# A two-layer fp32 encoder trunk with eight experts: who loads the expert rows, and the order of the last expert's work

## The chip, the cores and the metric

The kernel runs on one core of one Trainium2 chip. The metric is the device time of one execution in microseconds (us), the median of several runs; lower is better. One further execution was taken with the hardware profiler, and all rows and spans below come from it.

## The reference, cut to what matters

Two layers work on 256 tokens of width 1024, in float32. Each layer norms the tokens, mixes them through four gated branches, adds a cross attention, and ends in a feed-forward part. In the second layer that part is a mixture of eight experts, and the change touches this part alone:

```
logits = h @ router                            # 256 tokens x 8 experts
w      = softmax(two largest logits per token)
for e in range(8):
    g, u = split(h @ w_gu[e])                  # 1024 -> 2 x 2816
    y   += combine[:, e] * ((silu(g) * u) @ w_down[e])   # 2816 -> 1024
x = x + y
```

## The kernel before, in words

**Three-part products.** A product in fp32 quality is made of three matmuls in a rounded format: high part by high part, low by high, high by low (`product`, L563 to L567). Each tile of weights arrives from memory in a raw buffer; ScalarE (ACT) rounds it to its high part `w_hi` (L1131), VectorE (DVE) subtracts this from the raw tile to get the low part `w_lo` (L1515), and only then TensorE (PE) may use the tile.

**Items.** The expert part works through items. An item is one expert with up to 128 of the tokens that chose it, so there are 8 items here (16 if an expert had more than 128 tokens). Each item streams 70 tiles of weights, which the program numbers m = 0 to 69: for each of three blocks of hidden columns (1024, 1024 and 768 wide) 8 gate tiles (`E_G`, into the PSUM banks A0 and A1), 8 up tiles (`E_U`, into G0 and G1), and down tiles (`E_D`), which add up in A2 and A3. The down tiles of a block stand one block later in the stream; those of the last block (6 tiles) stand in the next item, behind its first block. The last item has no next one, so its stream goes on to m = 75: m = 62 to 69 are the down tiles of the middle block (the "second down product"), and m = 70 to 75 those of the last block (the "last down product"). A gate or up tile costs PE six matmuls (two of each three over 512 columns and, in the last block, 256 columns), a down tile six over 512 columns.

**Rings and the order of the work.** 14 raw buffers, 7 pairs of `w_hi` and `w_lo`. SyncE (SP) issues the load of tile m as soon as DVE has split tile m - 14 (L428); ACT splits tile m when PE has used tile m - 7. Every engine's list is written out by hand: `e_split_to(i, m)` splits all tiles below m, and `ahead_of(m)` splits up to four tiles past m before the engine turns to other work. That other work is, per block: ACT's silu of the gates (L1425) and DVE's product with the up part (`e_act`, L1956); PE transposes `e_act` into the banks T0 and T1 (L1013), ACT rounds it to `e_aT_hi` (L1416), and DVE makes `e_aT_lo` (L1944); these are what the down product multiplies.

**The expert rows.** Item 0's tokens are picked by matmuls (`gather_first`). For all further items DVE numbers the rows (`number_rows`, in item 0 behind the splits up to m = 30), GpSimd (POOL) scatters the normed tokens into a memory table `e_rows` by four indirect transfers (L543, semaphore `e_rows_out`), and SP loads one item's 128 rows into `e_row` (L441, L444) from inside its weight stream, between the up tiles and the first down tiles of the middle block. L440 makes SP wait there for all four scatters. PE transposes `e_row` (`turn_rows`, L971) near the end of the item before the one that needs it.

**The outputs.** ACT copies A2 and A3 to `y_made` (L1431), POOL stores that to the table `y_rows` (L550). After item 6 POOL gathers the token rows of all items before the last back into `y_back` by four indirect transfers (L556), and DVE adds them to the residual `xs` (`add_back`, L1983: four operations over 128x1024, each waiting for the one before). In the last item they stand inside its third block, in two pairs. The last item's own output doesn't go through memory: ACT rounds A2 and A3 to `ye_hi` (L1436), DVE makes `ye_lo` (L1990), PE scatters by matmuls with the transposed selection (L1087), DVE adds with the weights of the tokens (L2057), and SP stores the output (L484).

Of the kernel before, what the change touches and what calls it, by code (L numbers as in the profile page):

```python
# [124 lines left out]
def trunk(nc, consts, x, mem, positions, norm_mix_g, w_in, conv_w, conv_b, conv_ln_g, conv_ln_b, pool_w,  # L125
# [3 lines left out]
    with ctx:  # L129
# [207 lines left out]
        def _(sp):  # L337
# [96 lines left out]
                for t in range(E_BLOCKS[b][1] // P):  # L434
                    e_load(i, m0 + t, dn(E_BLOCKS[b][0] // P + t))

            def e_load_rows(i):

                if isinstance(i, int):
                    sp.wait_ge(S("e_rows_out"), 16 * 2 * TT)  # L440
                    sp.dma_start(e_row[:], e_rows[i]).then_inc(S("e_row_in"), 16)  # L441
                else:
                    sp.wait_ge(S("gathered"), 2 * i)
                    sp.dma_start(e_row[:], e_rows[bass.ds(i, 1)].rearrange("a p n -> (a p) n")).then_inc(S("e_row_in"), 16)  # L444

            def e_load_item(i, gu, dn, dn_before, following=None):

                for b, (c0, width) in enumerate(E_BLOCKS):
                    for at, half0 in ((E_G[b], 0), (E_U[b], D_FF)):
                        if b == 0 and dn_before is None:  # L450
                            at += E_SKIP
                        for k in range(KT):
                            e_load(i, at + k, gu(k, half0 + c0, width), width)
                    if b == 1 and following is not None:
                        e_load_rows(following)
                    if b:
                        e_load_down(i, E_D[b - 1], b - 1, dn)
                    elif dn_before is not None:
                        e_load_down(i, E_D[2], 2, dn_before)
# [10 lines left out]
            e_load_item(0, lambda k, c0, width: gu_e[0, k, :, c0:c0 + width], lambda j: dn_e[0, j], None, 1)  # L470
            sp.wait_ge(S("items"), 1)
            items = sp.snap(NE + sp.value_load(more_items[0:1, 0:1], min_val=0, max_val=NE))
            with sp.Fori(1, items - 1) as i:
                e = sp.snap(i & (NE - 1))
                before = sp.snap((i + (NE - 1)) & (NE - 1))
                e_load_item(i, gu_of(e), dn_of(e), dn_of(before), sp.snap(i + 1))
            e_load_item(sp.snap(items - 1), gu_of(NE - 1), dn_of(NE - 1), dn_of(NE - 2))
# [11 lines left out]
        def _(pool):  # L489
# [51 lines left out]
            for j in range(2):  # L541
                for tt in range(TT):
                    pool.indirect_dma_start(e_rows.rearrange("i s n -> (i s) n"),  # L543
                                            bass.IndirectOffsetOnAxis(row_no[:, 0, tt, j:j + 1], 0),
                                            xn[:, tt, :], None).then_inc(S("e_rows_out"), 16)
            pool.wait_ge(S("items"), 1)
            items = pool.snap(NE + pool.value_load(more_items[0:1, 0:1], min_val=0, max_val=NE))
            with pool.Fori(0, items - 1) as i:
                pool.wait_ge(S("y_made"), 2 * i + 2)
                pool.dma_start(y_rows[bass.ds(i, 1)].rearrange("a p n -> (a p) n"), y_made[:]).then_inc(S("y_stored"), 16)  # L550
# [11 lines left out]
        def _(pe):  # L562
# [451 lines left out]
                    if c in (3, tiles - 1):  # L1014
                        mm.then_inc(S("e_actT"), 1)

            def e_down(i, m0, b, i_at):

                g = 3 * i + b
                for t in range(E_BLOCKS[b][1] // P):  # L1020
                    if t % 4 == 0:
                        pe.wait_ge(S("e_aT_hi"), 2 * g + t // 4 + 1)
                        pe.wait_ge(S("e_aT_lo"), 2 * g + t // 4 + 1)
                    e_have(i_at, m0 + t)
                    wh, wl = e_whi[e_slot(m0 + t)], e_wlo[e_slot(m0 + t)]
                    for nb in range(2):
                        sl = slice(nb * 512, nb * 512 + 512)
                        mm = product(A[2 + nb][:], e_aT_hi[:, t, :], e_aT_lo[:, t, :], wh[:, sl], wl[:, sl],
                                     b == 0 and t == 0, b == 2 and t == E_BLOCKS[2][1] // P - 1)
                    mm.then_inc(used, 1)  # L1030

            def item(i, first=False, last=False):
                for b in range(3):
                    g_at, u_at = (x[b] + (E_SKIP if first and b == 0 else 0) for x in (E_G, E_U))
                    for k in range(KT):
                        if b == 0 and k % 4 == 0:
                            pe.wait_ge(S("eT_hi"), 2 * i + k // 4 + 1)
                            pe.wait_ge(S("eT_lo"), 2 * i + k // 4 + 1)
                        if k == 0 and not (first and b == 0):
                            pe.wait_ge(S("e_silu"), 6 * i + 2 * b)  # L1040
                        e_wide(i, g_at + k, b, k, A[:2])
                        if k == 3 and b:
                            if b == 2 and last:
                                pe.wait_ge(S("selT_out"), 1)
                            e_transposed(i, b - 1)
                        elif k == 3 and not first:
                            e_transposed(i - 1, 2)
                    for k in range(KT):
                        if k == 0 and not (first and b == 0):
                            pe.wait_ge(S("e_act"), 6 * i + 2 * b)  # L1050
                        e_wide(i, u_at + k, b, k, G)
                    if b == 0:
                        if not first:
                            e_down(i - 1, E_D[2], 2, i)
                    elif b == 1:
                        if not first:
                            pe.wait_ge(S("y_made"), 2 * i)
                        if last:
                            turn_selection(i)
                        e_down(i, E_D[0], 0, i)  # L1060
                    else:
                        if not last:
                            pe.wait_ge(S("e_aT_lo"), 6 * i + 4)
                            turn_rows(i + 1)
                        e_down(i, E_D[1], 1, i)

            pe.wait_ge(S("xn_hi"), TT)
            pe.wait_ge(S("xn_lo0"), 1)
# [6 lines left out]
                item(i)  # L1075
            last = pe.snap(items - 1)
            item(last, last=True)
            e_transposed(last, 2)
            e_down(last, 0, 2, items)

            pe.wait_ge(S("selT_out"), 1)
            for nb in range(2):
# [10 lines left out]
        def _(act_e):  # L1093
# [318 lines left out]
            def e_round(i, b):  # L1412
                for j in range(2):
                    c1 = min(4 * j + 4, E_BLOCKS[b][1] // P)
                    act_e.wait_ge(S("e_actT"), 2 * (3 * i + b) + j + 1)
                    nc.scalar.activation(e_aT_hi[:, 4 * j:c1, :].rearrange("p c t -> p (c t)"), T[j][:, 0:(c1 - 4 * j) * P],  # L1416
                                         ACT.Copy).then_inc(S("e_aT_hi"), 1)

            def e_gates(i, b, m):
# [13 lines left out]
            def round_outputs(i):  # L1433
                act_e.wait_ge(S("y_stored"), 16 * i + 16)
                for nb in range(2):
                    nc.scalar.activation(ye_hi[:, nb * 512:nb * 512 + 512], A[2 + nb][:], ACT.Copy).then_inc(S("ye_hi"), 1)  # L1436

            def item(i, first=False, last=False):
# [8 lines left out]
                for b in range(3):  # L1447
# [10 lines left out]
                    if b == 1 and last:  # L1458
                        ahead_of(E_D[0])
                        act_e.wait_ge(S("selT"), 1)  # L1460
                        nc.scalar.activation(selT[:], T[0][:, 0:2 * P], ACT.Copy).then_inc(S("selT_out"), 1)
                ahead_of(E_D[1])
                if not last:
                    round_gathered(i + 1)
                e_split_to(i, end)

# [8 lines left out]
            e_nxt[0] = E_LEAD  # L1475
            last = act_e.snap(items - 1)
            item(last, last=True)
            e_round(last, 2)
            act_e.wait_ge(used, e_count(items, 5))
            round_outputs(last)  # L1480


        @block.vector
        def _(dve):
# [455 lines left out]
            def e_rest(i, b):  # L1940
                for j in range(2):
                    c1 = min(4 * j + 4, E_BLOCKS[b][1] // P)
                    dve.wait_ge(S("e_aT_hi"), 2 * (3 * i + b) + j + 1)
                    v.tensor_tensor(e_aT_lo[:, 4 * j:c1, :].rearrange("p c t -> p (c t)"), T[j][:, 0:(c1 - 4 * j) * P],  # L1944
                                    e_aT_hi[:, 4 * j:c1, :].rearrange("p c t -> p (c t)").bitcast(F32),
                                    ALU.subtract).then_inc(S("e_aT_lo"), 1)

            def e_products(i, b, m):
# [43 lines left out]
            def item(i, first=False, last=False):  # L1992
# [8 lines left out]
                for b in range(3):  # L2001
# [3 lines left out]
                        e_rest(i, b - 1)  # L2005
                    if b == 1 and first:
                        number_rows()
                    if b == 2 and last:
                        for tt in range(TT):
                            ahead_of(E_U[2] + 1 + 4 * tt)  # L2010
                            add_back(tt)
                    ahead_of(done)
                    e_products(i, b, done)
                    if b == 0 and not first:
                        ahead_of(E_D[2] + 5)
                    if b == 0 and last:
                        select(i)
                ahead_of(E_D[1])
                if not last:
                    rest_gathered(i + 1)  # L2020
                e_split_to(i, end)

# [25 lines left out]
            e_nxt[0] = E_LEAD  # L2048
            last = dve.snap(items - 1)
            item(last, last=True)  # L2050
            e_rest(last, 2)
            rest_outputs(last)
            for nb in range(2):
                sl = slice(nb * 512, nb * 512 + 512)
# [26 lines left out]
```

## Time and profile before

| | us |
|---|---|
| median of 3 runs | 1557.87 (1557.05 to 1569.24) |
| the profiled execution, its own time | 1556.73 |
| its span in the trace | 1555.0 |
| PE busy | 1498.3 (96% of the span) |
| DVE busy | 1168.2 (75%) |
| ACT busy | 1010.5 (65%) |
| GpSimd busy | 77.1 (5%) |
| the 16 DMA engines | 427.89 MB moved, mean 275 GB/s |

The span runs from the first to the last instruction of the trace; the profiled execution's own time is 1.7 us longer. The expert part begins near 761 us and takes the second half of the span. Matmuls overlap, so a busy PE may still run at its lower clock; the granted clock is shown as a share of full speed (2.4 GHz is 1.00).

### The profile page before, as it was taken

How to read it: one execution, taken by the hardware profiler on the slowest of the kernel's cores; microseconds unless marked ns; L12 is line 12 of the kernel's file. 1: busy time of each engine (PE TensorE's matmuls, PEld its weight loads, DVE VectorE, ACT ScalarE, POOL GpSimd, SP SyncE). 2: the span in 40 equal slices, each digit the busy share in tenths (PEclk: the TensorE clock that was granted, in tenths of full speed). 3: DMA queues.
4: the chain of work that ended last, by engine and by line, in shares of the span. 5: the costliest groups of instructions: out<-in, count | busy, mean ns of one | idle time of the engine just before them, and what ended most of it. 6: DMA issues, size and time to landing. Idle time of an engine off the chain costs nothing.

```text
span 1555.0 us, 22408 instructions
## 1 busy us (share of the span) xinstructions
PE 1498.3 (96%) x7109; PEld 1220.1 (78%) x7109; DVE 1168.2 (75%) x1397; ACT 1010.5 (65%) x1268; POOL 77.1 (5%) x90
## 2 busy tenths in 40 slices
PE   7999988999999999988989999999999999999997
PEld 6778778788887778778768888888888888888885
DVE  5577775655555577675779888888898888988886
ACT  6574645544445574645668778877787777877773
POOL 2000030011100000030010000000000000000100
PEclk9999999999999999999999999999999999999999
DMA  9445452698864445455559999989999899999991
GB/s 314 159 150 175 157 168 82 209 344 310 310 192 151 147 148 178 152 178 184 166 217 405 409 402 357 405 321 410 367 362 402 330 410 347 387 383 381 387 381 68
DMA packets 168478, 427.89 MB, mean 275 GB/s; under 512 B 17424, under 2 KB 46304, under 8 KB 168256
## 3 DMA queue, kind: packets, MB, share of 16 engines
q1 hardware_dynamic: 160752, 400.85, 70.8%
q0 software_dynamic: 7632, 25.96, 4.4%
q8 instruction: 39, 0.64, 0.2%
q14 instruction: 55, 0.45, 0.1%
HBM read 402.62 MB, written 24.12 MB: 274 GB/s over the span
## 4 chain that ended last, share of the span: by engine, by line
PE 87%; DVE 6%; ACT 3%; issue 2%; DMA 1%; POOL 1%; SPq 0%; DVEq 0%; POOLq 0%; ACTq 0%
PE G L565 15%; PE G L567 15%; PE G L566 15%; PE A L565 12%; PE A L567 12%; PE A L566 12%; DVE w_lo L1503 1%; DVE w_lo L1515 1%; PE T L1013 1%; PE A L602 1%; ACT w_hi L1113 1%; PE T L621 1%; PE T L860 0%; ACT prob L1326 0%; DVE gates L1778 0%
## 5 line engine op out<-in xcount | busy, mean ns | idle before, releaser
L1503 DVE TENSOR_TENSOR w_lo<-raw,w_hi 128x1024 fp32r<-128x1024 f32 x218 | 269.0, 1247 | 133.9 <-ACT w_hi L1113 133.0
L1113 ACT ACTIVATE w_hi<-raw 128x1024 fp32r<-128x1024 f32 x218 | 226.8, 1058 | 189.0 <-PE G L567 149.8
L1515 DVE TENSOR_TENSOR w_lo<-raw,w_hi 128x1024 fp32r<-128x1024 f32 (+1 forms) x240 | 266.6, 1160 | 19.2 <-ACT w_hi L1131 18.9
L565 PE MATMUL G<-w_hi,hT_hi 128*128 128x512 f32 x656 | 267.3, 408 | 10.0 <-DVE w_lo L1503 4.2
L567 PE MATMUL G<-w_lo,hT_hi 128*128 128x512 f32 x656 | 261.7, 399 | 0.0
L566 PE MATMUL G<-w_hi,hT_lo 128*128 128x512 f32 x656 | 261.3, 398 | 0.0
L1131 ACT ACTIVATE w_hi<-raw 128x1024 fp32r<-128x1024 f32 (+1 forms) x240 | 232.8, 1009 | 37.1 <-PE A L567 32.2
L1515 DVE TENSOR_TENSOR w_lo<-spare_m,w_hi 128x1024 fp32r<-128x1024 f32 (+1 forms) x160 | 182.0, 1155 | 1.0 <-ACT w_hi L1131 0.2
L1131 ACT ACTIVATE w_hi<-spare_m 128x1024 fp32r<-128x1024 f32 (+1 forms) x160 | 156.8, 1004 | 12.7 <-PE A L567 11.0
L565 PEld LDWEIGHTS G<-w_hi,hT_hi 128*128 128x128 f32 x656 | 124.8, 190 | 44.4 <-issue 8.1
L565 PE MATMUL A<-w_hi,e_aT_hi 128*128 128x512 f32 x352 | 141.8, 403 | 10.9 <-DVE w_lo L1515 7.5
L567 PEld LDWEIGHTS G<-w_lo,hT_hi 128*128 128x128 f32 x656 | 124.8, 190 | 31.0
L566 PEld LDWEIGHTS G<-w_hi,hT_lo 128*128 128x128 f32 x656 | 125.0, 191 | 28.7 <-issue 0.5
L565 PE MATMUL A<-w_hi,eT_hi 128*128 128x512 f32 (+1 forms) x384 | 146.1, 380 | 0.0
L565 PE MATMUL G<-w_hi,eT_hi 128*128 128x512 f32 (+1 forms) x384 | 144.3, 376 | 0.9 <-DVE w_lo L1515 0.9
L566 PE MATMUL G<-w_hi,eT_lo 128*128 128x512 f32 (+1 forms) x384 | 144.4, 376 | 0.0
L567 PE MATMUL A<-w_lo,eT_hi 128*128 128x512 f32 (+1 forms) x384 | 144.3, 376 | 0.0
L567 PE MATMUL G<-w_lo,eT_hi 128*128 128x512 f32 (+1 forms) x384 | 144.2, 376 | 0.0
L566 PE MATMUL A<-w_hi,eT_lo 128*128 128x512 f32 (+1 forms) x384 | 144.2, 376 | 0.0
L567 PE MATMUL A<-w_lo,e_aT_hi 128*128 128x512 f32 x352 | 141.2, 401 | 0.0
L566 PE MATMUL A<-w_hi,e_aT_lo 128*128 128x512 f32 x352 | 140.9, 400 | 0.0
L1515 DVE TENSOR_TENSOR w_lo<-spare_h,w_hi 128x1024 fp32r<-128x1024 f32 (+1 forms) x80 | 91.4, 1169 | 8.3 <-ACT w_hi L1131 7.4
(401 smaller groups left out, 2265.5 us busy)
## 6 DMA issues: line engine op xcount, KB each, us to landing
raw<-in_moe_w_gu SPq DMA_DIRECT2D x114, 512.0 KB, 7.6
spare_m<-in_moe_w_gu SPq DMA_DIRECT2D x71, 512.0 KB, 7.7
raw<-in_moe_w_down SPq DMA_DIRECT2D x70, 512.0 KB, 7.4
raw<-in_w_gate SPq DMA_DIRECT2D x128, 256.0 KB, 3.2
spare_m<-in_moe_w_down SPq DMA_DIRECT2D x49, 512.0 KB, 8.3
raw<-in_ffn_w_gu SPq DMA_DIRECT2D x88, 256.0 KB, 3.9
raw<-in_moe_w_gu SPq DMA_DIRECT2D x56, 384.0 KB, 5.6
raw<-in_w_in SPq DMA_DIRECT2D x80, 256.0 KB, 4.4
```

Of the source, the lines that this page charges most:

```text
L565: pe.matmul(dst, a_hi, b_hi, start=first, stop=False)
L566: pe.matmul(dst, a_lo, b_hi, start=False, stop=False)
L567: return pe.matmul(dst, a_hi, b_lo, start=False, stop=last)
L602: mm = pe.transpose(TB[b][:, (kt % 2) * 256 + tt * P:(kt % 2) * 256 + tt * P + P], src[:, tt, kt * P:kt * P + P], ident)
L621: mm = pe.transpose(dst[:, c * SEQ + tt * P:c * SEQ + tt * P + P], src(tt, slice(c * P, c * P + P)), ident)
L1013: mm = pe.transpose(T[c // 4][:, (c % 4) * P:(c % 4) * P + P], e_act[:, c * P:c * P + P], ident)
L1113: nc.scalar.activation(w_hi[slot(k)][:], buffer[:], ACT.Copy).then_inc(hi_ready, 1)
L1131: nc.scalar.activation(e_whi[j][:, 0:width], e_raw[e_raw_slot(m)][:, 0:width], ACT.Copy).then_inc(hi_ready, 1)
L1503: v.tensor_tensor(w_lo[slot(k)][:], buffer[:], w_hi[slot(k)][:].bitcast(F32), ALU.subtract).then_inc(lo_ready, 1)
L1515: v.tensor_tensor(e_wlo[j][:, cols], e_raw[e_raw_slot(m)][:, cols], e_whi[j][:, cols].bitcast(F32), ALU.subtract).then_inc(lo_ready, 1)
```

## The change

1. SP no longer loads the expert rows. POOL does: right behind its scatters it waits for `e_rows_out` and loads item 1's rows, and in its loop, behind the store of item i's output, it waits for `gathered` and loads item i + 2's. SP's last item moves into its loop. The waits themselves are the same, on another engine.
2. `add_back` leaves the third block of the last item and stands behind DVE's last split (m = 75).
3. In the last item PE transposes the last block's `e_act` ahead of the fifth tile (m = 66) of the second down product, where it stood behind that product before. ACT and DVE turn it behind their split of m = 69, where it stood behind m = 75, and write it to `eT_hi` and `eT_lo`, which nobody reads any more by then.
4. The last down product runs one half of the output columns after the other: all six tiles for A2, then all six for A3, with one signal (`last_made`) behind each half. ACT rounds each half at its signal.

```
             def e_load_item(i, gu, dn, dn_before):
...
-                    if b == 1 and following is not None:
-                        e_load_rows(following)
...
+            pool.wait_ge(S("e_rows_out"), 16 * 2 * TT)
+            pool.dma_start(e_row[:], e_rows[1]).then_inc(S("e_row_in"), 16)
+            with pool.Fori(0, items - 2) as i:
+                store_outputs(i)
+                pool.wait_ge(S("gathered"), 2 * i + 4)
+                pool.dma_start(e_row[:], e_rows[bass.ds(i + 2, 1)].rearrange("a p n -> (a p) n")).then_inc(S("e_row_in"), 16)
+            store_outputs(pool.snap(items - 2))
...
             def e_down(i, m0, b, i_at, then_turn=False):
...
                 for t in range(E_BLOCKS[b][1] // P):
+                    if t == 4 and then_turn:
+                        e_transposed(i, 2)
...
-            e_transposed(last, 2)
-            e_down(last, 0, 2, items)
+            tiles = E_BLOCKS[2][1] // P
+            for nb in range(2):
+                sl = slice(nb * 512, nb * 512 + 512)
+                for t in range(tiles):
+                    if nb == 0 and t % 4 == 0:
+                        pe.wait_ge(S("e_aT_hi"), 6 * last + t // 4 + 5)
+                        pe.wait_ge(S("e_aT_lo"), 6 * last + t // 4 + 5)
+                    if nb == 0:
+                        e_have(items, t)
...
+                    mm = product(A[2 + nb][:], eT_hi[:, t, :], eT_lo[:, t, :], wh[:, sl], wl[:, sl], False, t == tiles - 1)
+                mm.then_inc(S("last_made"), 1)
...
             def round_outputs(i):
                 act_e.wait_ge(S("y_stored"), 16 * i + 16)
                 for nb in range(2):
+                    act_e.wait_ge(S("last_made"), nb + 1)
...
-                    if b == 2 and last:
-                        for tt in range(TT):
-                            ahead_of(E_U[2] + 1 + 4 * tt)
-                            add_back(tt)
...
-                ahead_of(E_D[1])
-                if not last:
+                ahead_of(E_D[1] + 3 * last)
+                if last:
+                    e_rest(i, 2, eT_lo, eT_hi)
+                else:
                     rest_gathered(i + 1)
                 e_split_to(i, end)
...
-            e_rest(last, 2)
+            for tt in range(TT):
+                add_back(tt)
             rest_outputs(last)
```

SP's list in item 0, at the end of the middle block's up tiles: the row load stands between the last up tile and the first down tile before.

```order
 L431 DMA raw4<-in_moe_w_gu 128x1024
 L431 DMA raw5<-in_moe_w_gu 128x1024
-L441 DMA e_row<-e_rows 128x1024
 L431 DMA spare0<-in_moe_w_down 128x1024
 L431 DMA spare_m1<-in_moe_w_down 128x1024
```

The four `raw` loads and the down loads now follow each other with nothing between. POOL's list from the scatters on, now (L538 is the store of an item's output, L543 and L547 are the row loads):

```order
L531 DMA e_rows<-xn,row_no 2048x1024 x4
L541 TENSOR_LOAD more_items
L541 ISA x2
L543 DMA e_row<-e_rows 128x1024
L544 UNCONDITIONAL_BRANCH
L544 ISA
L538 ISA
L538 DMA y_rows<-y_made 128x1024
L546 REGISTER_ALU
L547 ISA
L547 DMA e_row<-e_rows 128x1024
```

Before, the scatters were followed by the loop with the store alone. DVE's list in the last item, before, from the second pair of `add_back` (L1983) to the turned activations (`e_aT_lo`); what is left out are further splits, their address registers and the first half of `e_act`:

```order
L1983 SCALAR_TENSOR_TENSOR xs<-y_back,row,xs 128x1024 x2
L1514 REGISTER_ALU
L1515 TENSOR_TENSOR w_lo<-raw,w_hi 128x1024
...
L1956 TENSOR_TENSOR e_act<-e_silu,G 128x256
L1514 REGISTER_ALU
L1515 TENSOR_TENSOR w_lo<-spare,w_hi 128x1024
...
L1515 TENSOR_TENSOR w_lo<-spare_m,w_hi 128x1024
L1944 TENSOR_TENSOR e_aT_lo<-T,e_aT_hi 128x512
L1944 TENSOR_TENSOR e_aT_lo<-T,e_aT_hi 128x256
L1990 TENSOR_TENSOR ye_lo<-A,ye_hi 128x512 x2
```

And now, from the product `e_act` on (L1526 is the split, L1955 the turned activations, L1994 `add_back`):

```order
L1967 TENSOR_TENSOR e_act<-e_silu,G 128x256
...
L1526 TENSOR_TENSOR w_lo<-spare_m,w_hi 128x1024
L1955 TENSOR_TENSOR eT_lo<-T,eT_hi 128x512
L1955 TENSOR_TENSOR eT_lo<-T,eT_hi 128x256
L1525 REGISTER_ALU
L1526 TENSOR_TENSOR w_lo<-spare_m,w_hi 128x1024
...
L1526 TENSOR_TENSOR w_lo<-spare_m,w_hi 128x1024
L1994 SCALAR_TENSOR_TENSOR xs<-y_back,row,xs 128x1024 x4
L2001 TENSOR_TENSOR ye_lo<-A,ye_hi 128x512 x2
```

The turned activations move six splits forward, and the four additions move from the third block to the place right ahead of `ye_lo`. DVE's list holds the same operations as before.

## Rows read from the trace of the kernel before

**Rows 1.** The waits of PE over the span: us in total, times, longest.

```profile
PE A L565 <- DVE w_lo L1515: 7.5, 2, 5.6
...
PE A L565 <- DVE e_aT_lo L1944: 3.4, 1, 3.4
...
PE G L565 <- DVE w_lo L1515: 0.9, 1, 0.9
```

**Rows 2.** Stretches of the expert part: length, busy time by engine, PEclk, DMA, GB/s.

```profile
810.00:820.00 10.00, 4.37 (x13) 3.20 (x12) 4.57 (x4) 4.91 (x5) 0.00 (x0) 0.70 0.97 378
830.00:860.00 30.00, 30.00 (x163) 25.63 (x162) 27.75 (x30) 25.58 (x33) 0.00 (x0) 1.00 1.03 406
955.00:1051.00 96.00, 96.00 (x454) 78.92 (x453) 84.65 (x85) 73.74 (x87) 0.56 (x1) 1.00 0.97 372
1472.00:1489.00 17.00, 17.00 (x76) 13.65 (x75) 15.32 (x16) 14.03 (x17) 6.01 (x5) 1.00 1.02 398
```

**Rows 3.** SP's own list in item 0: start, us, what.

```profile
782.11 3.74 SPq L431 DMA_DIRECT2D raw<-in_moe_w_gu  x4
809.37 0.33 SPq L441 DMA_DIRECT2D e_row<-e_rows  x1
```

**Rows 4.** The chain that ended last, in order of time, around PE's stop.

```profile
805.01 4.35 DMA e_rows<-xn,row_no
...
809.74 4.34 DMA spare<-in_moe_w_down
...
815.19 1.24 DVE w_lo L1515
```

**Rows 5.** PE's timeline around that stop; nothing runs between the second and the third.

```profile
805.88 0.40 PE L565 MATMUL G<-w_hi,eT_hi 128*128 128x512 f32 x1
...
810.55 0.39 PE L567 MATMUL G<-w_lo,eT_hi 128*128 128x512 f32 x1
816.56 0.76 PE L565 MATMUL A<-w_hi,e_aT_hi 128*128 128x512 f32 x1 [5.63 <-DVE w_lo L1515]
...
820.91 0.39 PE L566 MATMUL A<-w_hi,e_aT_lo 128*128 128x512 f32 x1
```

**Rows 6.** DVE's timeline in item 0: the splits up to m = 37.

```profile
802.65 4.63 DVE L1515 TENSOR_TENSOR w_lo<-raw,w_hi 128x1024 fp32r<-128x1024 f32 x4
```

**Rows 7.** PE's timeline from the last up product to the end.

```profile
1508.49 0.40 PE L565 MATMUL G<-w_hi,eT_hi 128*128 128x512 f32 x1
...
1514.67 0.27 PE L567 MATMUL G<-w_lo,eT_hi 128*128 128x256 f32 x1
...
1532.92 0.82 PE L1013 MATMUL T<-cst,e_act 128*128 128x128 f32 x6
...
1546.91 0.39 PE L567 MATMUL A<-w_lo,e_aT_hi 128*128 128x512 f32 x1
```

**Rows 8.** DVE's timeline in the same stretch.

```profile
1512.15 2.60 DVE L1983 SCALAR_TENSOR_TENSOR xs<-y_back,row,xs 128x1024 f32<-128x1024 f32 x2
...
1536.17 1.02 DVE L1944 TENSOR_TENSOR e_aT_lo<-T,e_aT_hi 128x512 fp32r<-128x512 f32 x2
...
1548.05 1.29 DVE L1990 TENSOR_TENSOR ye_lo<-A,ye_hi 128x512 fp32r<-128x512 f32 x2 [10.86 <-ACT ye_hi L1436]
```

**Rows 9.** ACT's timeline: four splits in a row, and two turned activations.

```profile
1512.46 3.89 ACT L1131 ACTIVATE w_hi<-raw 128x1024 fp32r<-128x1024 f32 x4
...
1533.56 0.87 ACT L1416 ACTIVATE e_aT_hi<-T 128x512 fp32r<-128x512 f32 x2 [0.76 <-PE T L1013]
```

**Rows 10.** Transfers issued from 860 to 1500 us: count, size, median us to landing.

```profile
raw<-in_moe_w_gu SPq DMA_DIRECT2D x92, 512.0 KB, 7.8
...
y_rows<-y_made POOLq DMA_DIRECT2D x7, 512.0 KB, 7.1
...
y_back<-y_rows,row_no POOLq DMA_INDIRECT x4, 9.4
```

**Rows 11.** PE's first transposes of the loaded rows, in the chain.

```profile
847.60 0.87 PE T L971 x8
```

More of the change, by code:

```diff
@@ L435, in e_load_down, with e_load_item @@
                     e_load(i, m0 + t, dn(E_BLOCKS[b][0] // P + t))
[L437 to L446, printed above, removed]
+            def e_load_item(i, gu, dn, dn_before):
                 for b, (c0, width) in enumerate(E_BLOCKS):
@@ L468, in dn_of @@
                 return lambda j: dn_e[bass.ds(e, 1), j].rearrange("a p n -> (a p) n")
-            e_load_item(0, lambda k, c0, width: gu_e[0, k, :, c0:c0 + width], lambda j: dn_e[0, j], None, 1)
+            e_load_item(0, lambda k, c0, width: gu_e[0, k, :, c0:c0 + width], lambda j: dn_e[0, j], None)
             sp.wait_ge(S("items"), 1)
             items = sp.snap(NE + sp.value_load(more_items[0:1, 0:1], min_val=0, max_val=NE))
-            with sp.Fori(1, items - 1) as i:
+            with sp.Fori(1, items) as i:
                 e = sp.snap(i & (NE - 1))
                 before = sp.snap((i + (NE - 1)) & (NE - 1))
-                e_load_item(i, gu_of(e), dn_of(e), dn_of(before), sp.snap(i + 1))
-            e_load_item(sp.snap(items - 1), gu_of(NE - 1), dn_of(NE - 1), dn_of(NE - 2))
+                e_load_item(i, gu_of(e), dn_of(e), dn_of(before))
             for t in range(E_BLOCKS[2][1] // P):
@@ L545, in _, with store_outputs @@
                                             xn[:, tt, :], None).then_inc(S("e_rows_out"), 16)
+            def store_outputs(i):
+                pool.wait_ge(S("y_made"), 2 * i + 2)
+                pool.dma_start(y_rows[bass.ds(i, 1)].rearrange("a p n -> (a p) n"), y_made[:]).then_inc(S("y_stored"), 16)
             pool.wait_ge(S("items"), 1)
             items = pool.snap(NE + pool.value_load(more_items[0:1, 0:1], min_val=0, max_val=NE))
-            with pool.Fori(0, items - 1) as i:
-                pool.wait_ge(S("y_made"), 2 * i + 2)
-                pool.dma_start(y_rows[bass.ds(i, 1)].rearrange("a p n -> (a p) n"), y_made[:]).then_inc(S("y_stored"), 16)
+            pool.wait_ge(S("e_rows_out"), 16 * 2 * TT)
[5 more added lines that the diff above has]
+            store_outputs(pool.snap(items - 2))
             pool.wait_ge(S("y_stored"), 16 * items)
@@ L1015, in e_transposed, with e_down @@
                         mm.then_inc(S("e_actT"), 1)
-            def e_down(i, m0, b, i_at):
+            def e_down(i, m0, b, i_at, then_turn=False):
                 g = 3 * i + b
                 for t in range(E_BLOCKS[b][1] // P):
+                    if t == 4 and then_turn:
+                        e_transposed(i, 2)
                     if t % 4 == 0:
@@ L1064, in item @@
                             turn_rows(i + 1)
-                        e_down(i, E_D[1], 1, i)
+                        e_down(i, E_D[1], 1, i, then_turn=last)
             pe.wait_ge(S("xn_hi"), TT)
@@ L1077, in _ @@
             item(last, last=True)
-            e_transposed(last, 2)
-            e_down(last, 0, 2, items)
+            tiles = E_BLOCKS[2][1] // P
[7 more added lines that the diff above has]
+                        e_have(items, t)
+                    wh, wl = e_whi[e_slot(t)], e_wlo[e_slot(t)]
+                    mm = product(A[2 + nb][:], eT_hi[:, t, :], eT_lo[:, t, :], wh[:, sl], wl[:, sl], False, t == tiles - 1)
+                mm.then_inc(S("last_made"), 1)
             pe.wait_ge(S("selT_out"), 1)
@@ L1410, in round_gathered, with e_round @@
                                          ACT.Copy).then_inc(S("eT_hi"), 1)
-            def e_round(i, b):
+            def e_round(i, b, dst=e_aT_hi):
                 for j in range(2):
@@ L1415, in e_round @@
                     act_e.wait_ge(S("e_actT"), 2 * (3 * i + b) + j + 1)
-                    nc.scalar.activation(e_aT_hi[:, 4 * j:c1, :].rearrange("p c t -> p (c t)"), T[j][:, 0:(c1 - 4 * j) * P],
+                    nc.scalar.activation(dst[:, 4 * j:c1, :].rearrange("p c t -> p (c t)"), T[j][:, 0:(c1 - 4 * j) * P],
                                          ACT.Copy).then_inc(S("e_aT_hi"), 1)
@@ L1461, in item @@
                         nc.scalar.activation(selT[:], T[0][:, 0:2 * P], ACT.Copy).then_inc(S("selT_out"), 1)
-                ahead_of(E_D[1])
-                if not last:
+                ahead_of(E_D[1] + 3 * last)
+                if last:
+                    e_round(i, 2, eT_hi)
+                else:
                     round_gathered(i + 1)
@@ L1477, in _ @@
             item(last, last=True)
-            e_round(last, 2)
-            act_e.wait_ge(used, e_count(items, 5))
             round_outputs(last)
@@ L1938, in rest_gathered, with e_rest @@
                                     ALU.subtract).then_inc(S("eT_lo"), 1)
-            def e_rest(i, b):
+            def e_rest(i, b, dst=e_aT_lo, hi=e_aT_hi):
                 for j in range(2):
@@ L1943, in e_rest @@
                     dve.wait_ge(S("e_aT_hi"), 2 * (3 * i + b) + j + 1)
-                    v.tensor_tensor(e_aT_lo[:, 4 * j:c1, :].rearrange("p c t -> p (c t)"), T[j][:, 0:(c1 - 4 * j) * P],
-                                    e_aT_hi[:, 4 * j:c1, :].rearrange("p c t -> p (c t)").bitcast(F32),
+                    v.tensor_tensor(dst[:, 4 * j:c1, :].rearrange("p c t -> p (c t)"), T[j][:, 0:(c1 - 4 * j) * P],
+                                    hi[:, 4 * j:c1, :].rearrange("p c t -> p (c t)").bitcast(F32),
                                     ALU.subtract).then_inc(S("e_aT_lo"), 1)
@@ L2017, in item @@
                         select(i)
-                ahead_of(E_D[1])
-                if not last:
+                ahead_of(E_D[1] + 3 * last)
+                if last:
+                    e_rest(i, 2, eT_lo, eT_hi)
+                else:
                     rest_gathered(i + 1)
```

## The prediction

> **What bounds the kernel now.** I read the busy times first: PE is busy for 96% of the span, so a change gains only where it closes a gap of PE or shortens the end. The stretches say the same of the expert part: in 955 to 1051 us PE is busy 96.00 of 96.00 us at full clock, with DVE at 84.65, ACT at 73.74 and memory at 372 GB/s [rows 2]. Nothing can be won in such an item. The waits of PE then name the gaps [rows 1]: PE waits for DVE's split 7.5 us in two places, one of them 5.6 us, once 3.4 us for `e_aT_lo`, once 0.9 us for a split of an up tile. The 5.6 us stand in item 0, all the others in the last item. Behind such a gap PE pays twice: between 810 and 820 us the granted clock is 0.70 [rows 2], so part of it is at the lower of its two levels (1.2 GHz).
>
> **Item 0, cause.** SP's list shows the last weight load at 782.11 (a group of 3.74 us, so to 785.85) and then nothing until the row load at 809.37 [rows 3]: 23.5 us in which no weights are asked for. SP stands in L440, behind the four scatters. The chain confirms it: scatter until 809.36, first down tile issued at 809.74 and landed at 814.08, split by DVE from 815.19, and then PE [rows 4]. PE had used up its tiles at 810.8 [rows 5].
>
> **Item 0, what goes.** The row load leaves SP's list, so the load of m = 38 waits only for DVE's split of m = 24, long done, and the 14 buffers stay full. A matmul over 512 columns starts every 0.2335 us: 20 steps from 805.88 to 810.55 [rows 5]. The next one would start at 810.78 and starts at 816.56: 5.78 us. From there ten matmuls take until 820.91, 4.35 us where full clock needs 2.34: 2.01 us more. Sum **7.8 us**. What is late next: DVE. It ends the split of m = 37 at 807.28 [rows 6], takes 1.13 us per tile (4.63 us for four, the last with its tail), and would have m = 38 at 808.4 where PE wants it at 810.8. PE needs 6 x 0.2335 = 1.40 us per tile, so DVE's lead grows. ACT needs 0.95 (3.89 for four [rows 9]). No wait follows.
>
> **Item 0, what is added.** POOL now issues the row load once its scatters landed, at about the same 809 us; PE transposes the rows at 847.60 [rows 11], 7.8 us earlier now, so 839.8. Even at the 9.4 us of the gathers on POOL's queue, once for the scatters (issued by 807) and once for the load, it is there by 826. What gets worse is memory: the scatters (4 x 512 KB = 2.1 MB) and the load (0.5 MB) now meet the weight stream. Bounds: at the 406 GB/s that the core reached in 830 to 860 us [rows 2] the 2.6 MB are 6.4 us of transfer, so the weights come at most 6.4 us later; at best nothing. A load lands in 7.8 us [rows 10] and has 13 splits, some 18 us, before ACT wants it, so 7.8 + 6.4 = 14.2 us still fits. The nearest row is the four gathers into `y_back`, the same 2.1 MB beside the same stream: PE busy 17.00 of 17.00 us [rows 2]. I take **0**.
>
> **Items 1 to 6.** SP loses one issue (0.33 us [rows 3]) and an already fulfilled wait per item, POOL gains both. PE has no gap there, so 0. POOL's load waits behind the store of the output, which comes after tile 21 of the item; `turn_rows` comes after tile 61, 40 tiles of some 1.3 us later, so it has about 50 us.
>
> **Last item, PE.** From the start of the last up product, 1508.49, its work is: 8 up tiles at 1.05 us (six take from 1508.49 to 1514.79, the last matmul of the sixth starting at 1514.67 [rows 7]), 14 down tiles at 1.40, six transposes at some 0.6 (0.82 with their tail). That is 8.4 + 19.6 + 0.6 = 28.6 us, so PE could end at 1537.1; it ended at 1546.91 + 0.23 = 1547.1. The 10.0 us are the waits (0.9, 7.5 - 5.6 = 1.9, 3.4 [rows 1]), 6.2 in all, and 3.8 of lower clock and starting costs behind them. For one: the last 36 matmuls begin when `e_aT_lo` is nearly done, at 1537.1 [rows 8], and take until 1547.1, 10.0 us where 8.4 would do.
>
> Does the new order allow it? DVE: from 1512.15 on, its list up to 1537.19 is, with hardly a pause, two splits of 768 columns (0.87), ten of 1024 (1.13), `e_act` and `e_aT_lo` (1.0 each), four additions (2.60 a pair, 5.4 in all) [rows 8]. Without the additions in front it has m = 60 at 1513.0 (PE wants it at 1514.8), m = 65 at 1518.4 (1521.1), `e_act` at 1519.4 (transposes at 1522.5), m = 69 at 1524.0 (1527.3), the turned activations at 1525.0 (1528.7, as the two ACT operations take 0.87 [rows 9] behind the transposes, until 1523.9). Then six splits until 1531.8. The last down product now takes a tile in three matmuls, 0.70 us, from 1528.7 on: it wants m = 70 to 75 at 1528.7, 1529.4, ... 1532.2, and DVE delivers from 1526.1 in steps of 1.13 to 1531.8. The margin shrinks from 2.6 to 0.4 us, and holds. ACT splits m = 75 last, behind PE's use of m = 68 (1527.3), by 1529.8: in time.
>
> **Last item, the end.** DVE then does its four additions, 1531.8 to 1537.2. The half A2 is complete at 1532.9 and rounded; `ye_lo` can start the moment DVE is free, at 1537.2. Before, DVE had finished the same list at 1537.19 and then idled 10.86 us until `ye_lo` at 1548.05 [rows 8]. The list holds the same operations, so this idle time is what the end can gain; scatter, addition and store behind `ye_lo` keep their order. **10.8 us.** PE and DVE come out within 0.2 us of each other, so a delay on either side shows in the time at once. Bounds: nothing (PE waits as before) to 12 (if DVE saves its small pauses too); I take 10.8, the row of the idle time.
>
> **Sum.** 7.8 + 10.8 = 18.6 us. The profiled execution's own time is 1556.73 (span 1555.0), which gives 1538.1. The median of the runs is 1557.87, 1.1 above it; I put the median after at **1538.5 us**, 1.2% faster. A measurement of this kernel tells about 1% (15.6 us, so 1542.3) from no change.
>
> **Rivals.**
> - *The scatters push the stream back.* If indirect writes hurt the stream more than the gathers did, the weights come later than the 18 us allow, and PE stops in item 0 as before: of the first term 0 to 4 us remain, time 1542.5 to 1546. For: DMA share is 0.97 to 1.03 in every item, so there is little room; if memory bound the stream as it is, closing SP's gap would give nothing at all, 1545.9. Against: the gathers did no harm, and memory gave 406 GB/s over 30 us where the items take 372 [rows 2].
> The Trainium skill's page "DMA: Bandwidth & Descriptors" (Specifications) puts the memory limit of a core near 358 GB/s, which would make this the likeliest case. The 406 GB/s contradict that figure here.
> - *The last down product starves.* The 0.4 us margin is gone if turned activations or splits come 1 to 2 us later; PE then stops within it, and the lower clock adds 1.6 us. Or DVE's additions end later. The end gives 7 instead of 10.8: 1542.3.
> - *Slower: the row load on POOL's queue.* Per item the store of the output and the row load, 1 MB, now come from one queue at one moment beside the stream, instead of two moments apart. At 406 GB/s that is 2.6 us of transfer, below the 10 us that a load has to spare. If, unlike that, it stalled PE in each of seven items by d, each would cost d + 2 us with the lower clock. From d = 0.7 on (7 x 2.7 = 18.9) the gain is gone; at d = 1.5 the time is 1538.1 + 24.5 = 1562.6. Against: the same 1 MB moves in each item before, and PE waits in none of them [rows 2].
> - *The row load itself is late.* GpSimd writes the descriptors of its transfers itself, and would have to be held up by over 13 us in item 0, some 45 us later. The store of the output shows no such thing: 7.1 us to landing while DVE is busy at 88% [rows 10, 2]. Price per us of delay beyond that: 1 us, plus 2 for the clock; at 2 us in item 0 alone 1542.
> The Trainium skill's page "SBUF — State Buffer" (the "DVE blocks DMA" trap) says that a transfer issued from GpSimd can wait for its descriptors while DVE holds the port that they share, and advises to issue from SP or ScalarE. It speaks for this last rival, and against the change; the 7.1 us don't bear it out for this operation of DVE.
> - *The load of m = 38 was held by something else*, and the first term is 0: excluded by [rows 4], but for 1 in 100.
>
> **How the numbers follow.** Forecast 0.73, its own range 1536 to 1541.5; scatters 0.09; starving end 0.12; the slower rival 0.03; the late row load 0.02; the last 0.01. The range 1535 to 1546 leaves out the slow rival and a tenth of the others. Faster by over 1%: the forecast, nearly all, 0.71, and a half of the starving end, 0.06: 0.77. Slower by over 1% needs the slow rival at its dearest with other losses: 0.03. The rest, 0.20, is within 1%.
>
> **What would show it.** Right: SP's list has no gap at 786 us; PE's waits hold no entry of 5.6 us, and the clock in item 0 stays 1.00; the two waits in the third block and the 3.4 us for the turned activations are gone; DVE is busy from 1504 to 1529 of the new span and `ye_lo` follows the additions with no idle time. Wrong: a wait of ACT for a transfer near 815 us (first rival), a wait of PE in the last down product (second), waits that repeat each 95.6 us (third), a wait of PE before `turn_rows` (fourth).

## The result and the profile after

| | before | after |
|---|---|---|
| median of the first comparison, 5 runs each | 1562.63 us (1557.05 to 1569.24) | 1546.12 us (1543.62 to 1547.13) |
| ratio | | 0.9894, interval 0.9865 to 0.9924 |
| profiled execution, span | 1555.0 us | 1544.5 us |
| all runs of this study | median 1563.3, 68 runs | median 1546.2, 17 runs |

The kernel is 1.1% faster. Its median is 7.6 us above the forecast of 1538.5 us and 0.1 us above the upper end of the range, 1546.0. Yet what the prediction says of the two places comes out.

**Item 0.** SP's own list of the kernel after (start, us, what), to be read beside [rows 3]: the down loads follow the `raw` loads with no gap.

```profile
790.40 3.74 SPq L431 DMA_DIRECT2D raw<-in_moe_w_gu  x4
794.95 0.33 SPq L431 DMA_DIRECT2D spare<-in_moe_w_down  x1
796.08 0.33 SPq L431 DMA_DIRECT2D spare_m<-in_moe_w_down  x1
```

The waits of PE from 740 us to the end (total, times, longest), beside [rows 1]:

```profile
PE T L959 <- DVE lg L1923: 0.9, 1, 0.9
PE G L563 <- DVE oT_lo L1849: 0.9, 1, 0.9
PE A L1097 <- ACT ye_hi L1447: 0.6, 1, 0.6
PE T L979 <- DVE sel L1940: 0.3, 1, 0.3
```

The waits of 5.6, 1.9, 3.4 and 0.9 us are gone. From the first products of the experts to the end only the 0.6 us are left, and they stand at the last output's scatter by matmuls, where PE waited 1.6 us before.

**The end.** DVE's timeline of the last item, beside [rows 8]:

```profile
1524.40 1.02 DVE L1955 TENSOR_TENSOR eT_lo<-T,eT_hi 128x512 fp32r<-128x512 f32 x2
...
1531.17 1.22 DVE L1526 TENSOR_TENSOR w_lo<-spare_m,w_hi 128x1024 fp32r<-128x1024 f32 x1
1532.30 5.24 DVE L1994 SCALAR_TENSOR_TENSOR xs<-y_back,row,xs 128x1024 f32<-128x1024 f32 x4
1537.58 0.69 DVE L2001 TENSOR_TENSOR ye_lo<-A,ye_hi 128x512 fp32r<-128x512 f32 x1
1538.45 0.69 DVE L2001 TENSOR_TENSOR ye_lo<-A,ye_hi 128x512 fp32r<-128x512 f32 x1 [0.18 <-ACT ye_hi L1447]
```

`ye_lo` follows the additions at once; the 10.86 us of idle time are gone. ACT had the first half rounded long before. The additions end at 1537.54, and PE starts the last matmul of the last down product just before:

```profile
1537.39 0.40 PE L565 MATMUL A<-w_lo,eT_hi 128*128 128x512 f32 x1
```

**Where the rest is.** POOL's timeline (the first scatter, the row load for item 1, the first store), after:

```profile
807.40 1.12 POOL L531 DMA_INDIRECT e_rows<-xn,row_no  x1 [47.03 <-DVE row_no L1988]
...
822.49 0.60 POOL L543 DMA_DIRECT2D e_row<-e_rows  x1 [7.22 <-DMA e_rows<-xn,row_no]
893.47 0.56 POOL L538 DMA_DIRECT2D y_rows<-y_made  x1 [70.39 <-ACT y_made L1441]
```

And before:

```profile
799.11 1.12 POOL L543 DMA_INDIRECT e_rows<-xn,row_no  x1 [42.50 <-DVE row_no L1977]
...
892.98 0.59 POOL L550 DMA_DIRECT2D y_rows<-y_made  x1 [86.01 <-ACT y_made L1431]
```

The first scatter starts 8.3 us later than before, though nothing ahead of it was changed. From there the trace gives two clean distances. To the first store: 93.9 us before, 86.1 after, 7.8 less. To the end of the span: 1555.0 - 799.11 = 755.9 before, 1544.5 - 807.40 = 737.1 after, **18.8 us less**; the sum had 18.6. So the gain is there, and 8.3 us were lost in a part that the change doesn't touch. The last stores (L550 before, L538 after) divide the rest:

```profile
1466.54 0.53 POOL L550 DMA_DIRECT2D y_rows<-y_made  x1 [95.08 <-ACT y_made L1431]
1467.07 0.54 POOL L538 DMA_DIRECT2D y_rows<-y_made  x1 [94.37 <-ACT y_made L1441]
```

From there to the end it takes 1555.0 - 1466.54 = 88.5 us before and 1544.5 - 1467.07 = 77.4 us after, 11.0 less.

### The profile page after: what moved, and what is told of

Read it like the earlier page. It is cut to its first block, busy times and chain, and to the rows that moved or that the text cites. A ratio compares the mean times of both kernels' runs of the same rounds, so it can differ in the third digit from the quotient of the medians.

```text
span 1544.5 us, 22557 instructions
## 1 busy us (share of the span) xinstructions
PE 1499.5 (97%) x7109; PEld 1223.5 (79%) x7109; DVE 1167.0 (76%) x1397; ACT 1008.8 (65%) x1268; POOL 81.6 (5%) x97
## 4 chain that ended last, share of the span: by engine, by line
PE 90%; DVE 3%; ACT 3%; issue 2%; POOL 1%; DMA 0%; SPq 0%; DVEq 0%; ACTq 0%; POOLq 0%
PE G L563 16%; PE G L565 15%; PE G L564 15%; PE A L565 12%; PE A L564 12%; PE A L563 12%; PE T L1011 1%; PE A L600 1%; DVE w_lo L1514 1%; ACT w_hi L1123 1%; PE T L858 1%; POOL merged L507 1%; PE T L619 1%; ACT prob L1336 0%; PE T L979 0%
## 5 line engine op out<-in xcount | busy, mean ns | idle before, releaser
L1514 DVE TENSOR_TENSOR w_lo<-raw,w_hi 128x1024 fp32r<-128x1024 f32 x218 | 264.9, 1228 | 133.8 <-ACT w_hi L1123 133.0
L1526 DVE TENSOR_TENSOR w_lo<-raw,w_hi 128x1024 fp32r<-128x1024 f32 (+1 forms) x240 | 265.8, 1156 | 18.5 <-ACT w_hi L1141 18.5
L1526 DVE TENSOR_TENSOR w_lo<-spare_m,w_hi 128x1024 fp32r<-128x1024 f32 (+1 forms) x160 | 181.7, 1151 | 2.1 <-ACT w_hi L1141 1.2
L563 PE MATMUL A<-w_hi,eT_hi 128*128 128x512 f32 (+1 forms) x396 | 151.4, 382 | 0.0
L565 PE MATMUL A<-w_lo,eT_hi 128*128 128x512 f32 (+1 forms) x396 | 149.6, 378 | 0.0
L564 PE MATMUL A<-w_hi,eT_lo 128*128 128x512 f32 (+1 forms) x396 | 149.5, 377 | 0.0
L563 PE MATMUL A<-w_hi,e_aT_hi 128*128 128x512 f32 x340 | 134.8, 397 | 0.0
L565 PE MATMUL A<-w_lo,e_aT_hi 128*128 128x512 f32 x340 | 134.3, 395 | 0.0
L564 PE MATMUL A<-w_hi,e_aT_lo 128*128 128x512 f32 x340 | 134.3, 395 | 0.0
L1526 DVE TENSOR_TENSOR w_lo<-spare_h,w_hi 128x1024 fp32r<-128x1024 f32 (+1 forms) x80 | 91.4, 1166 | 8.7 <-ACT w_hi L1141 7.7
```

The lines of the kernel that those rows point to most:

```text
L563: pe.matmul(dst, a_hi, b_hi, start=first, stop=False)
L564: pe.matmul(dst, a_lo, b_hi, start=False, stop=False)
L565: return pe.matmul(dst, a_hi, b_lo, start=False, stop=last)
L1514: v.tensor_tensor(w_lo[slot(k)][:], buffer[:], w_hi[slot(k)][:].bitcast(F32), ALU.subtract).then_inc(lo_ready, 1)
L1526: v.tensor_tensor(e_wlo[j][:, cols], e_raw[e_raw_slot(m)][:, cols], e_whi[j][:, cols].bitcast(F32), ALU.subtract).then_inc(lo_ready, 1)
```

## The experiments

Each run below is read twice: by its median, and by the distance from the first scatter to the end of its profiled execution, which leaves out the part ahead. Experiments 5 to 7 have one execution each, so only the distance counts there; it repeats to 0.4 us in the kernel before (755.9, 756.3) and to 0.1 us in the kernel after (737.1 three times). Two theories on the lost 8.3 us are put to the test. Theory A: the part ahead of the experts varies from execution to execution, whatever the program. Theory B: the changed program makes that part slower.

**1. The kernel before, again**, no edit.

> The kernel before, unchanged. Marker: the first scatter of the normed tokens, 799.11 us into the span of the first profile before and 807.40 in the one after, though nothing ahead of it was changed. Theory A (the part ahead of the experts varies from run to run, by where TensorE is at its lower clock): the scatter starts anywhere between 799 and 812 us, the granted clock of 755 to 775 us is below 1.00 in some executions of this kernel too, and the spans of its runs scatter by 5 us or more, longer where the clock is lower. Theory B (the changed program makes the earlier part slower): the scatter starts at 799 to 800 us again, and 755 to 775 us is at 1.00. Both: from the scatter to the end 755.9 us, as in the first profile.

Measured: median 1562.91 us of 12 runs (1557.01 to 1568.92), ratio 0.9983 (0.9963 to 1.0003). The first scatter starts at 805.12, 6.0 us later than in the first profile of the same program, and the distance to the end is 1561.4 - 805.12 = 756.3 us:

```profile
805.12 1.13 POOL L543 DMA_INDIRECT e_rows<-xn,row_no  x1 [47.30 <-DVE row_no L1977]
```

The stretch 755 to 775 us of this profile:

```profile
755.00:775.00 20.00, 18.64 (x85) 16.20 (x85) 14.11 (x40) 8.77 (x11) 2.39 (x1) 0.74 0.23 70
```

of the first profile before:

```profile
755.00:775.00 20.00, 18.75 (x102) 15.48 (x101) 17.82 (x43) 12.41 (x14) 1.60 (x1) 1.00 0.37 118
```

and of the kernel after:

```profile
755.00:775.00 20.00, 18.62 (x90) 16.02 (x89) 14.92 (x41) 9.15 (x14) 2.40 (x1) 0.74 0.16 54
```

Behind the span stand the busy times of PE, PEld, DVE, ACT and POOL, and behind these the granted clock (0.74, 1.00, 0.74). The unchanged kernel falls to 0.74 too; PE starts 85 matmuls in that stretch instead of 102. Theory B has nothing left to explain.

**2. Part 1 alone** (GpSimd loads the rows, the first ahead of its loop over the experts and the others in it, as in the change).

```
 before's kernel
-                    if b == 1 and following is not None:
-                        e_load_rows(following)
+            pool.wait_ge(S("e_rows_out"), 16 * 2 * TT)
+            pool.dma_start(e_row[:], e_rows[1])
...
```

> The kernel before with part 1 of the change alone (GpSimd loads the rows). Both theories: SP has no gap in item 0, TensorE no wait of 5.6 us, and from the first scatter to the end it takes 755.9 - 7.8 = 748.1 us. Theory A: ratio of the times 0.995, with an interval wide enough to reach 0.99 to 1.00, and the start of the scatter is scattered like that of the kernel before. Theory B, if this part does the harm: the scatter starts at 807 us and the time is that of before.

Measured: ratio 0.9954 (0.9932 to 0.9975), median 1558.83. First scatter 810.95, distance to the end 749.05: 6.9 us less than 755.9, not 7.8. To the last store (L537 in this kernel, at 1470.60) it is 7.8 less, so the first term is whole. The rest of the waits of PE tells where 0.9 us went back:

```profile
PE A L562 <- DVE e_aT_lo L1941: 4.7, 1, 4.7
PE A L562 <- DVE w_lo L1512: 1.8, 1, 1.8
PE A L1084 <- DVE ye_lo L1987: 1.6, 1, 1.6
PE G L562 <- DVE w_lo L1512: 0.9, 1, 0.9
```

Behind the wait of 1.8 us PE stayed at full clock here and reached the transposes 8.9 us after it, where the kernel before took 10.0. It then waited 4.7 instead of 3.4 us for VectorE, and the last down product took 10.8 instead of 10.0 us, with more of it at the lower clock. Where the lower clock falls moves a wait as well.

**3. Parts 2 to 4 alone.** The kernel after with SP's row loads and POOL's loop of before.

> The kernel before with parts 2 to 4 alone (additions last, activations turned early, halves in turn); SP loads the rows. Both theories: from the first scatter to the end 755.9 - 10.8 = 745.1 us, the wait of 5.6 us in item 0 stays. Theory A: ratio about 0.993. Theory B, if these parts do the harm: the scatter starts at 807 us.

Measured: ratio 0.9923 (0.9895 to 0.9951), median 1553.18. First scatter 811.13, distance 1556.3 - 811.13 = 745.2: 10.7 us less, as expected. The wait in item 0 is back (5.7 us).

**4. The kernel after, again**, no edit.

> The changed kernel, unchanged. Both theories: from the first scatter to the end 737.1 us (1544.5 - 807.4), as in the first profile, 18.8 less than before. Theory A: the start of the scatter moves between executions and is 799 to 803 us in some of them, and the fastest runs come below 1542 us. Theory B: the scatter starts at 807 us again, 755 to 775 us is at 0.74 again, and no run is below 1543 us.

Measured: median 1546.22 us of 6 runs (1538.01 to 1550.23), ratio 0.9878 (0.9849 to 0.9907). First scatter 804.66, distance 1541.8 - 804.66 = 737.1. The fastest run, 1538.01, is the forecast's 1538.1 for an execution like the one that the sum was made on. The scatter of this profile did not start at 799 to 803 us, and the clock of 755 to 775 us is 0.74 again; that part of the expectation is not shown. The fastest run wasn't profiled. Its span is 1536.4 us, so if the distance of 737.1 us holds for it too, its scatter started at 799.3.

**5. Part 2 undone.**

```
+                    if b == 2 and last:
+                        for tt in range(TT):
+                            ahead_of(E_U[2] + 1 + 4 * tt)
+                            add_back(tt)
...
-            for tt in range(TT):
-                add_back(tt)
             rest_outputs(last)
```

> The changed kernel with part 2 undone: the four additions stand inside the third block of the last item again. From the first scatter to the end the changed kernel takes 737.1 us. My theory (VectorE's list decides): waits of about 0.9 and 1.9 us come back in the last item, VectorE ends its last split at the same distance from the start of the block as before, the last down product waits some 0.7 us, and the end comes 4 us later: 741 us. Rival (the additions are hidden inside the block now that the activations turn early): under 738 us.

Measured: 1547.2 - 805.18 = 742.0 us, 4.9 more than the kernel after, where 4 were expected. PE waits 0.9 us for an up tile and 2.5 us in five places for down tiles:

```profile
PE A L563 <- DVE w_lo L1526: 2.5, 5, 1.8
PE G L563 <- DVE w_lo L1526: 0.9, 1, 0.9
```

**6. Part 3 undone.** The last activations are turned ahead of the last down product again, and split before its weights; ACT's rounding moves likewise.

```
-                        e_down(i, E_D[1], 1, i, then_turn=last)
+                        e_down(i, E_D[1], 1, i, then_turn=False)
...
+            e_transposed(last, 2)
...
+                e_split_to(i, end)
+                if last:
+                    e_rest(i, 2, eT_lo, eT_hi)
```

> The changed kernel with part 3 undone: the last activations are transposed behind the second down product and turned behind the last split. My theory: TensorE waits 3.1 us for them and runs 1.6 us longer at its lower clock behind that, less what the additions hid: 740.9 us from the first scatter to the end (737.1 + 3.8). Rival (the halves in turn hide the wait): under 738.5 us.

Measured: 1547.5 - 806.01 = 741.5 us, 4.4 more; PE waits 2.7 us for `eT_lo` where 3.1 were expected:

```profile
PE A L563 <- DVE eT_lo L1956: 2.7, 1, 2.7
```

**7. Part 4 undone.**

```
-            for nb in range(2):
-                for t in range(tiles):
+            for t in range(tiles):
+                for nb in range(2):
```

> The changed kernel with part 4 undone: the last down product takes both halves of each tile, and both halves end together. My theory: TensorE ends at the same time; rounding the first half no longer hides behind the second, so ye_lo starts 0.6 us later: 737.7 us from the first scatter to the end. Rival (the halves are the main part of the gain): 739 us or more.

Measured: 1542.2 - 804.78 = 737.4 us, 0.3 more. VectorE does its additions while PE ends, as in the kernel after, and then waits 0.34 us for the first half:

```profile
1529.65 5.24 DVE L1994 SCALAR_TENSOR_TENSOR xs<-y_back,row,xs 128x1024 f32<-128x1024 f32 x4
1535.24 1.29 DVE L2001 TENSOR_TENSOR ye_lo<-A,ye_hi 128x512 fp32r<-128x512 f32 x2 [0.34 <-ACT ye_hi L1447]
```

So the halves in turn bring next to nothing here: the additions are as long as what they would hide. Parts 2 and 3 carry the end: taken out singly, with all the others in place, they cost 4.9 and 4.4 us. What either brings alone on the kernel before was not run.

**8. More idle matmuls ahead of the experts**, on the kernel after. Idle matmuls (`keep_warm`) are matmuls whose result nobody reads; they only keep PE busy.

```
-            keep_warm(T[0], 13)
+            keep_warm(T[0], 17)
...
-            keep_warm(T[0], 4)
+            keep_warm(T[0], 6)
```

> The changed kernel with six more idle matmuls ahead of the experts (17 in place of 13, and 6 in place of 4), which fill TensorE's waits at 759 and 762 us. They are no part of the result. Theory A' (the lower clock of 762 to 772 us, seen in five of six profiles, follows from TensorE's pauses and narrow matmuls there): the granted clock of that stretch is 1.00, and from the transposes L600 at 751 us to the first scatter it takes 4 to 5 us less; the median is 3 to 5 us below that of the changed kernel, near 1542. Rival (the level there has another cause, such as the work 10 us earlier): clock at 0.74 as before, and the time is the same or 0.5 us longer.

Measured: median 1540.35 us of 6 runs (1535.60 to 1544.55), ratio to before 0.9862 (0.9834 to 0.9891). The stretch of its profile:

```profile
755.00:775.00 20.00, 19.79 (x117) 16.56 (x116) 16.95 (x44) 12.54 (x17) 2.39 (x1) 1.00 0.24 79
```

PE's timeline of the stretch where the kernel after waited 0.94 us ahead of the counting matmuls; now it waits nowhere there:

```profile
758.74 4.13 PE L613 MATMUL T<-w_hi 128*128 128x512 f32 x17
762.90 0.39 PE L959 MATMUL T<-lg,cst 128*128 128x8 f32 x2
```

From the transposes L600 (754.53 here, 754.24 in the kernel after) to the first scatter it takes 48.7 us, where the kernel after takes 53.2: 4.5 less, the first scatter starting at 803.24. The distance from there to the end is 737.2, as in the kernel after. By the medians it is the fastest version of the study, 5.8 us below the kernel after where 3 to 5 were expected. Its interval overlaps that of the kernel after, but in 86 of the 102 pairs of one of its 6 runs with one of the 17 of the kernel after it is the faster one.

**9. The same six matmuls on the kernel before.**

> The kernel before with the six additional idle matmuls (17 and 6 in place of 13 and 4) and nothing else. If the lower clock ahead of the experts is independent of the change: 755 to 775 us at 1.00, 4 to 5 us less there in most executions, ratio about 0.998 (the fastest executions of before lack that stretch of lower clock already), and from the first scatter to the end 756 us as before. If it came with the changed program: no difference from the kernel before.

Measured: ratio 0.999 (0.9969 to 1.0011), median 1560.6 of 12 runs. First scatter 799.42, clock of 755 to 775 us 1.00, distance 755.9. One profile can't show it (the first of before had the full clock without them), and the ratio is too close to 1 to tell from no effect: this run doesn't contradict the expectation and doesn't settle it.

**10. The kernel after, once more.**

> The changed kernel once more, for its spread: from the first scatter to the end 737.1 us, median 1543 to 1547 us, some execution at 1538 us; ratio 0.988.

Measured: median 1545.77 us of 6 runs (1538.89 to 1550.89), ratio 0.9896 (0.9858 to 0.9934). First scatter 805.77, distance 737.1.

## Why the prediction was wrong, point by point

- **The failed step is the last one of the sum**: "The median of the runs is 1557.87, 1.1 above it; I put the median after at 1538.5 us". It took the profiled execution for a typical one. (Its own step doesn't add up either: 1538.1 plus the 1.1 us is 1539.2.) It is among the fastest: of 68 runs of the kernel before 19 lie at 1557.0 to 1558.0, and the median is 1563.3. The three runs that stood ahead of the prediction already reached 1569.24, 0.7% above their median, and the range had no term for that. With the median of before at 1563.3 the same 18.6 us give 1544.7; measured are 1546.2 over all runs. That the range was missed by so little is chance: of the first five runs two, at 1543.62 and 1543.98, lie inside it. The centre was off by 7.6 us.
- **Why the runs differ.** The times of both kernels stand in four groups, each some 18 to 19 us lower in the kernel after: 1557.0 to 1558.0, 1562.2 to 1564.0, 1564.6 to 1566.9 and 1568.2 to 1569.6 before; 1538.0 to 1539.3, 1543.4 to 1544.5, 1546.1 to 1547.1 and 1550.2 to 1550.9 after. The mean granted clock goes with it: runs 2 and 4 of experiment 4, at 1546.40 and 1550.23 us, have 0.986 and 0.982, the one at 1538.01 has 0.992. The medians differ by 17.1 us and not by 18 to 19 because that of before lies in the second group and that of after in the third. One place of the lower clock is located by experiments 1 and 8: between 762 and 772 us, behind two pauses of PE and narrow matmuls, it falls to the lower level in most executions. The twelve profiles fall apart cleanly: GpSimd waits 42.5 us for the first scatter in three of them, with the clock at 1.00, and 47.0 to 47.3 us in nine, with a dip. Both profiles with the additional idle matmuls are among the three, and one of the ten without. So the dip costs some 4.5 us, and filling the pauses very likely takes it out; two profiles are few. Other places show in the traces: between 259 and 281 us the profile of the kernel after falls 3.2 us behind that of the kernel before, and between 726 and 746 us it falls 1.1 us behind, those of experiments 2 and 3 even 4.6. No run here took these away, and which of them make which group stays open.
- **The first term**, 7.8 us in item 0: right to 0.1 us, with its cause (experiment 2). What was added costs nothing, as taken: the row load is issued at 822.49 and takes 7.9 us, so it has landed by 830.4, or 822.1 without the 8.3 us of delay ahead, where the estimate was 826; PE transposes the rows at 847.94. The four scatters land in 8.9 us each beside the weights instead of 4.3, and no wait of ACT for a transfer follows.
- **The second term**, 10.8 us at the end: measured 11.0, by the distance from the last store to the end, and 10.7 in experiment 3. The margin of the last down product held, and both engines come out together as predicted.
- **Rivals.** The scatters don't push the stream back. In the kernel after memory moves 408 GB/s from 830 to 860 us. The 358 GB/s of the Trainium skill's page "DMA: Bandwidth & Descriptors" (Specifications) are given there as half of what a memory stack delivers to two cores. The kernel runs on one core, so the prediction was wrong to read them as a limit here, and the 408 GB/s don't contradict them. The starving end didn't come, nor a wait in each item. The row load issued by GpSimd lands in a median of 9.0 us, the one issued by SP in 8.9, so it isn't held up. The Trainium skill's page "SBUF — State Buffer" (the "DVE blocks DMA" trap) ties the wait for descriptors to VectorE operations in a mode that takes two of its ports; no run here shows that the subtractions run in that mode, so this case neither bears the trap out nor speaks against it. The rival that was missing is the one that decided: that one program's executions differ by up to 12.6 us (1557.01 to 1569.62), and the part ahead of the first scatter alone by 6.0 us between its two profiles.
- **The size against before.** The forecast was 1.2% faster; the three comparisons give 0.9894, 0.9878 and 0.9896, all within each other's intervals and with 0.988 in each.

Here is how the two transfers stand in the kernel after, issued between 860 and 1440 us (count, size, median us to landing):

```profile
y_rows<-y_made POOLq DMA_DIRECT2D x6, 512.0 KB, 7.1
e_row<-e_rows POOLq DMA_DIRECT2D x6, 512.0 KB, 9.0
```

and in the kernel before:

```profile
e_row<-e_rows SPq DMA_DIRECT2D x6, 512.0 KB, 8.9
```

## What to carry to other kernels

A queue that issues loads in order should hold no wait for a slow chain: 23.5 us of blocked issue cost 7.8 us of TensorE here, and another queue took the wait for nothing. Work for which data are ready long before belongs behind the last thing that the bounding engine waits for; put the lists of the two last engines side by side and let them end together. And before a sum is turned into a time, look at whether the profiled execution is a typical one: forecast the difference, and put the spread of the runs shown into the range.

## What the runs showed that was not expected

One program on one core takes 1557 to 1570 us, in four groups. The matmuls of `gather_first` show one cause: they start 0.11 us apart in the first profile before, where the granted clock of 764 to 775 us is 1.00,

```profile
761.64 0.28 PE L981 MATMUL T<-sel,xn_lo 128*128 128x128 f32 x1
761.75 0.27 PE L981 MATMUL T<-sel,xn_hi 128*128 128x128 f32 x1
```

and 0.22 us apart in the one after, where it is 0.53:

```profile
765.51 0.41 PE L979 MATMUL T<-sel,xn_lo 128*128 128x128 f32 x1
765.73 0.41 PE L979 MATMUL T<-sel,xn_hi 128*128 128x128 f32 x1
```

The Trainium skill's page "TensorE: Matmul & The Clock Gate" (Part 1: The HAM clock gate) says that the same kernel shows different numbers of slow matmuls from run to run, and puts the cost of one such ramp below 1% of a typical span. The trace agrees: the dip of 4.5 us is 0.3% of the span, and the 12 us between the lowest and the highest group are 0.8%. Yet 12 us are two thirds of the 18.6 us that were to be measured.
